# Two weight pieces with a semaphore per row block, an early first tile, and TensorE transposes for the last two tiles

### What is the reference?

```python
D_MODEL, BATCH, SEQ, CHUNK = 1024, 16, 4096, 64
FOX_HEADS, FOX_HEAD_DIM, RET_HEADS, RET_HEAD_DIM = 8, 64, 4, 128
u = rms_norm(h, pre_norm_gain[layer])
proj = jnp.einsum('bsd,de->bse', u, w_in[layer])            # 1024 x 4104
fq, fk, fv, fz, ff, rq, rk, rv, rz = jnp.split(proj, split_points, axis=-1)
f_logit = ff + fox_forget_bias[layer]
fox = forgetting_attention(fq, fk, fv, f_logit) * jax.nn.silu(fz)
ret = retention(rq, rk, rv) * jax.nn.silu(rz)               # group-normalised per head
mixed = jnp.concatenate([fox, ret], axis=-1)
out = jnp.einsum('bse,ed->bsd', mixed, w_out[layer])
h = h + rms_norm(out, post_norm_gain[layer])
```

### What was edited?

W is cut into two pieces instead of four: all retention columns with the forget logits, and all fox columns. Each row block of a piece has its own semaphore; VectorE scales a block when it lands, and TensorE waits block by block. GpSimd issues both pieces at the start, the first ahead of its memsets. The first tile of x is loaded ahead of the constants, which come in a new order, and the broadcast post-norm gain `g2` is loaded later, ahead of the first reload of x. In iteration 1 all fox projections, the second `wscale` and `wohalf` are moved behind the other stages. The last two mixed tiles are transposed by TensorE and copied to SBUF by VectorE, the last one into `uT[0]` so that it needs no free `mixT`; in the last iteration but one of the plan (`TP + 2`) the remaining attention steps and these transposes stand first. `ORDER` is a new order for all iterations.

```diff
+
+COLD_M = 2
-W_PIECE = {"rq": 0, "rk": 0, "rv": 1, "rz": 1, "fq": 2, "fk": 2, "fv": 3, "fz": 3}
-W_COLS = [(2048, 3080), (3080, 4104), (0, 1024), (1024, 2048)]
+
+W_PIECE = {"rq": 0, "rk": 0, "rv": 0, "rz": 0, "fq": 1, "fk": 1, "fv": 1, "fz": 1}
+W_COLS = [(2048, 4104), (0, 2048)]
...
 ORDER = """
-wscale B 0 / ff B / gn cb / load_cs b / f_add B / rq a 0 / load c / rq a 1 / rot_q a / load_cs a / radd_q a / rot_k a /
-square c / fz ca 0 / fz ca 1 / tanh_f ca / gate_f ca / rk a 0 / rk a 1 / mt e / lf B / fz cb 0 / fz cb 1 / rstd c / radd_k a /
-gate_f cb / rv a 0 / tanh_f cb / wscale B 1 / rt a / rv a 1 / rz a 0 / rz a 1 / rvs a / tanh_r a / xn c / xt c / gate_r a /
-csum B / out0 e 0 / out0 e 1 / osq0 e / og0 e / cumsum B / out1 e 0 / out1 e 1 / osq1 e / og1 e / mt f / load d / sc a / Sd a /
-orstd e / wscale B 2 / fqk0 B 0 / kv a / st a / fqk0 B 1 / fqk0_out B / ro a / oret a / stb a / post e / rq b 0 / rq b 1 /
-out0 f 0 / out0 f 1 / rot_q b / radd_q b / store e / rk b 0 / rk b 1 / reload f / bn a / gr a / rot_k b / osq0 f / out1 f 0 /
-out1 f 1 / radd_k b / og0 f / rt b / osq1 f / gn a / og1 f / rv b 0 / rv b 1 / rvs b / rz b 0 / post f / rz b 1 / orstd f /
-rstd d / tanh_r b / gate_r b / fqk1 B 0 / square d / fqk1 B 1 / kv b / store f / fqk1_out B / reload e+ / sc b / Sd b / st b /
-fqk2 B 0 / wscale B 3 / fqk2 B 1 / xn d / fqk2_out B / xt d / ro b / oret b / stb b / fqk3 B 0 / fqk3 B 1 / bn b / gr b /
-fv a 0 / fv a 1 / fv_out a / fv b 0 / fv b 1 / fv_out b / fqk3_out B / wohalf B
+wscale B 0 / ff B / gn cb / load_cs b / f_add B / rq a 0 / load c / rq a 1 / rot_q a / load_cs a / square c / radd_q a /
+rot_k a / fz ca 0 / fz ca 1 / tanh_f ca / gate_f ca / rstd c / rk a 0 / rk a 1 / mt e / lf B / fz cb 0 / fz cb 1 / radd_k a /
+gate_f cb / rv a 0 / tanh_f cb / rt a / rv a 1 / rz a 0 / rz a 1 / rvs a / tanh_r a / xn c / xt c / gate_r a / csum B /
+out0 e 0 / out0 e 1 / osq0 e / og0 e / cumsum B / out1 e 0 / out1 e 1 / Sd a / osq1 e / mt f / load d / sc a / orstd e /
+og1 e / wscale B 1 / fqk0 B 0 / fqk0 B 1 / fqk0_out B / ro a / kv a / stb a / post e / oret a / rq b 0 / st a / rq b 1 /
+out0 f 0 / out0 f 1 / rot_q b / radd_q b / store e / bn a / reload f / rk b 0 / rk b 1 / gr a / osq0 f / out1 f 0 / radd_k b /
+out1 f 1 / og0 f / rv b 0 / rot_k b / rv b 1 / rt b / osq1 f / gn a / og1 f / rvs b / post f / orstd f / rz b 0 / rz b 1 /
+tanh_r b / gate_r b / fqk1 B 0 / rstd d / square d / kv b / reload e+ / fqk1 B 1 / store f / fqk1_out B / sc b / Sd b / st b /
+fqk2 B 0 / fqk2 B 1 / fqk2_out B / xn d / ro b / oret b / stb b / fqk3 B 0 / fqk3 B 1 / bn b / gr b / fv a 0 / xt d / fv a 1 /
+fv_out a / fv b 0 / fv b 1 / fv_out b / fqk3_out B / wohalf B
...
+        if it == 1:
+            second = ("fqk0", "fqk1", "fqk2", "fqk3", "fqk0_out", "fqk1_out", "fqk2_out", "fqk3_out", "fv", "fv_out", "wohalf")
+            late = [x for x in here if x[0] in second or (x[0] == "wscale" and x[2] == 1)]
+            here = [x for x in here if x not in late] + late
...
+        if it == TP + 2:
+            here = [x for x in here if x[0] == "mt"] + [x for x in here if x[0] != "mt"]
+            while early > 0:
+                att_step(None)
+                early -= 1
...
-        if (stage == "xt" and g < COLD_X) or (stage == "rt" and g < COLD_R):
+        if (stage == "xt" and g < COLD_X) or (stage == "rt" and g < COLD_R) or (stage == "mt" and g >= NG - COLD_M):
...
-        w_in = [sem(f"w_in{k}") for k in range(4)]
+        w_in = [[sem(f"w_in{k}_{kc}") for kc in range(8)] for k in range(2)]
+        g2_in = sem("g2_in")
...
         def sp_program(e):
+            e.dma_start(out=xin[:, :], in_=x_d[0:128, :]).then_inc(x_in, 16)
             e.dma_start(out=ident[:, :], in_=ident_d[:, :]).then_inc(const_in, 16)
+            e.dma_start(out=g1t[:, :], in_=g1t_d[:, :]).then_inc(const_in, 16)
+            e.dma_start(out=fbt[:, :], in_=bcast_ap(fb_d, [[0, 128], [1, FOX_HEADS]])).then_inc(const_in, 16)
+            e.dma_start(out=triu[:, :], in_=triu_d[:, :]).then_inc(const_in, 16)
+            e.dma_start(out=rdec[:, :], in_=rdec_d[:, :]).then_inc(const_in, 16)
             e.dma_start(out=maskneg[:, :], in_=mask_d[:, :]).then_inc(const_in, 16)
-            e.dma_start(out=triu[:, :], in_=triu_d[:, :]).then_inc(const_in, 16)
             e.dma_start(out=dT[:, :, :].rearrange("p a b -> p (a b)"), in_=dT_d[:, :]).then_inc(const_in, 16)
-            e.dma_start(out=rdec[:, :], in_=rdec_d[:, :]).then_inc(const_in, 16)
-            e.dma_start(out=g1t[:, :], in_=g1t_d[:, :]).then_inc(const_in, 16)
-            e.dma_start(out=g2t[:, :], in_=bcast_ap(g2_d, [[0, 128], [1, D_MODEL]])).then_inc(const_in, 16)
-            e.dma_start(out=fbt[:, :], in_=bcast_ap(fb_d, [[0, 128], [1, FOX_HEADS]])).then_inc(const_in, 16)
...
                 elif stage == "reload":
+                    if g == 0:
+                        e.dma_start(out=g2t[:, :], in_=bcast_ap(g2_d, [[0, 128], [1, D_MODEL]])).then_inc(g2_in, 16)
...
-                elif stage == "mt":
+                elif stage == "mt" and g < NG - COLD_M:
...
-                    if g < 2:
-                        e.wait_ge(w_ready[W_PIECE[stage]], 1)
                 for kc in range(4 * half, 4 * half + 4):
+                    if g == 0:
+                        e.wait_ge(w_ready[W_PIECE[stage]], kc + 1)
...
+                elif stage == "mt" and g >= NG - COLD_M:
+                    e.wait_ge(mulf_done, 4 * (g // 2 + 1))
+                    e.wait_ge(gn_done, g + 1)
+                    cold_transposes(stage, g, mixed[:, g % 4, :])
...
-                    if g == 0:
-                        e.wait_ge(w_ready[0], 1)
                     for r in range(2):
                         for kc in range(8):
+                            if g == 0 and r == 0:
+                                e.wait_ge(w_ready[0], kc + 1)
...
-                        if g == 0:
-                            e.wait_ge(w_ready[2], 1)
                     c0 = COL["fq" if c < 2 else "fk"] + ((c % 2) * 2 + part) * 128
                     for kc in range(8):
+                        if g == 0:
+                            e.wait_ge(w_ready[1], kc + 1)
...
-                        e.wait_ge(mt_in, 16 * (g + 1))
+                        if g >= NG - COLD_M:
+                            e.wait_ge(cold_taken, cold["mt", g] + 1)
+                        else:
+                            e.wait_ge(mt_in, 16 * (g + 1))
                         if g == 0:
                             e.wait_ge(wo_ready, 1)
                     for kc in range(4 * part, 4 * part + 4):
-                        m = e.matmul(pj[b][:, :], lhsT=mixT[:, kc, :], rhs=WO[:, kc, half * 512:(half + 1) * 512],
+                        m = e.matmul(pj[b][:, :], lhsT=mixT[:, kc, :] if g < NG - 1 else uT[0][:, kc, 0:128], rhs=WO[:, kc, half * 512:(half + 1) * 512],
...
+                elif stage == "mt" and g >= NG - COLD_M:
+                    k = cold[stage, g]
+                    e.wait_ge(cold_full, k + 1)
+                    if g == NG - 1:
+                        e.tensor_copy(out=uT[0][:, :, 0:128], in_=cold_bank(k)).then_inc(cold_taken, 1)
+                    else:
+                        wait_full(e, "out1", g - 1)
+                        e.tensor_copy(out=mixT[:, :, :], in_=cold_bank(k)).then_inc(cold_taken, 1)
...
                 elif stage == "wscale":
                     if g > 0:
                         continue
-                    e.wait_ge(w_in[part], 128)
                     lo, hi = W_COLS[part]
                     for kc in range(8):
-                        t = e.tensor_scalar(out=W[:, kc, lo:hi], in0=W[:, kc, lo:hi], scalar1=g1t[:, kc:kc + 1], scalar2=None, op0=ALU.mult)
-                    t.then_inc(w_ready[part], 1)
+                        e.wait_ge(w_in[part][kc], 16)
+                        e.tensor_scalar(out=W[:, kc, lo:hi], in0=W[:, kc, lo:hi], scalar1=g1t[:, kc:kc + 1], scalar2=None, op0=ALU.mult).then_inc(w_ready[part], 1)
...
                 elif stage in ("og0", "og1"):
                     half = int(stage[2])
+                    if g == 0:
+                        e.wait_ge(g2_in, 16)
...
-                    e.dma_start(out=W[:, kc, lo:hi], in_=win_d[kc * 128:(kc + 1) * 128, lo:hi], max_dma_last_dim=4128).then_inc(w_in[k], 16)
+                    e.dma_start(out=W[:, kc, lo:hi], in_=win_d[kc * 128:(kc + 1) * 128, lo:hi], max_dma_last_dim=4128).then_inc(w_in[k][kc], 16)
+            load_weights(0)
             e.memset(negh[:, :], -0.5)
             e.memset(VA[:, :, :, 64:65].rearrange("p a b c -> p (a b) c"), 1.0).then_inc(pool_init, 1)
             reset_state()
-            load_weights(0)
-            e.wait_ge(const_in, 16 * 8)
+            load_weights(1)
+            e.wait_ge(const_in, 16 * 7)
             e.wait_ge(pool_init, 1)
...
-                    if g == 0:
-                        load_weights(1)
-                    elif g == 1:
-                        load_weights(2)
```

(21 more changed lines are left out.)

### Where does the old version spend its time?

One profiled execution on the slowest core, in us unless ns is written; L12 is line 12 of the kernel. 1 busy time (PEld: TensorE's weight loads), 2 busy tenths in 40 slices (PEclk: granted clock), 3 DMA queues, 4 the chain that ended last, 5 costly groups with the idle time before them and its releaser, 6 DMA issues.

```text
span 2163.8 us, 62029 instructions; the slowest of 8 cores (2139.5 to 2163.8 us)
## 1 busy us (share of the span) xinstructions
PE 2015.1 (93%) x21168; PEld 1177.3 (54%) x21168; DVE 990.5 (46%) x2224; ACT 1437.4 (66%) x1888; POOL 1331.7 (62%) x2158
## 2 busy tenths in 40 slices
PE   1499999999999999999999999999999999999976
PEld 0255555555555665565565555555556565655643
DVE  1456555555444443343346665555454444433411
ACT  0023455667778788888884455667677788888884
POOL 4244566666666776667675556666667667766653
PEclk9778899999999999999999999999999999999987
DMA  9933333433332332332234444443333232321102
GB/s 127 115 75 91 91 91 91 92 91 79 67 87 58 82 81 56 58 77 56 53 77 96 96 102 101 92 82 86 84 87 86 58 68 71 83 50 44 50 12 78
DMA packets 240491, 169.05 MB, mean 78 GB/s; under 512 B 201920, under 2 KB 210240, under 8 KB 240192
## 3 DMA queue, kind: packets, MB, share of 16 engines
q1 hardware_dynamic: 234432, 154.59, 31.3%
q0 software_dynamic: 5760, 10.50, 4.7%
HBM read 93.24 MB, written 33.55 MB: 59 GB/s over the span
## 4 chain that ended last, share of the span: by engine, by line
PE 86%; DMA 3%; issue 3%; DVE 3%; ACT 2%; POOL 2%; SPq 0%; DVEq 0%; POOLq 0%; ACTq 0%
PE pj L429 32%; PE pS L447 15%; PE pO L471 13%; PE pj L512 11%; PE pj L560 10%; PE pS L452 2%; DMA W<-w_in 2%; DMA xin<-x 1%; ACT PT L613 1%; POOL VS L866 1%; DVE QT L754 1%; PE pj L543 1%; PE pj L535 1%; PE pj L500 1%; PE pj L544 1%
## 5 line engine op out<-in xcount | busy, mean ns | idle before, releaser
L613 ACT ACTIVATE PT<-pS 128x1024 bf16<-128x1024 f32 (+1 forms) x1088 | 1069.8, 998 | 414.0 <-PE pS L447 322.8
L866 POOL TENSOR_TENSOR VS<-VA,w 128x260 bf16<-128x260 bf16 x1088 | 675.9, 641 | 236.8 <-PE pO L471 127.7
L429 PE MATMUL pj<-W,uT 128*128 128x512 bf16 x3072 | 777.5, 388 | 23.6 <-DVE W L671 15.4
L471 PEld LDWEIGHTS pO<-VS,PT 128*128 128x128 bf16 x8448 | 396.2, 98 | 232.0 <-issue 101.4
L471 PE MATMUL pO<-VS,PT 128*128 128x65 bf16 x8448 | 446.8, 194 | 33.3 <-ACT PT L613 13.4
L429 PEld LDWEIGHTS pj<-W,uT 128*128 128x128 bf16 x3072 | 263.8, 99 | 368.3 <-issue 166.6
L447 PE MATMUL pS<-QT,KT 64*128 64x256 bf16 (+1 forms) x4352 | 422.9, 273 | 0.0
L512 PE MATMUL pj<-uT,W 128*128 128x256 bf16 x2048 | 268.8, 278 | 20.7 <-DVE W L671 10.2
L560 PE MATMUL pj<-WO,mixT 128*128 128x512 bf16 x1024 | 265.0, 390 | 8.5 <-DMA mixT<-mixed 8.5
L512 PEld LDWEIGHTS pj<-uT,W 128*128 128x128 bf16 x2048 | 190.1, 99 | 71.1 <-issue 47.1
L641 DVE TENSOR_TENSOR t_cos<-pj,cst 128x512 f32<-128x512 f32 x128 | 88.2, 689 | 265.5 <-PE pj L429 246.0
(11 more groups left out here) (76 smaller groups left out, 1784.4 us busy)
## 6 DMA issues: line engine op xcount, KB each, us to landing
xin<-x SPq DMA_DIRECT2D x64, 512.0 KB, 5.0
xres<-x SPq DMA_DIRECT2D x64, 512.0 KB, 5.6
y<-o_sb SPq DMA_DIRECT2D x64, 512.0 KB, 3.8
W<-w_in POOLq DMA_DIRECT2D x24, 256.0 KB, 28.5
cst<-cossin SPq DMA_DIRECT2D x64, 64.0 KB, 4.2
W<-w_in POOLq DMA_DIRECT2D x8, 258.0 KB, 16.3
WO<-w_out POOLq DMA_DIRECT2D x8, 256.0 KB, 54.8
mixT<-mixed SPq DMA_TRANSPOSE x64, 3.1
```

The source lines that it names most:

```text
L429: m = e.matmul(pj[b][:, :], lhsT=uT[(g // 2) % 2][:, kc, (g % 2) * 128:(g % 2 + 1) * 128], rhs=W[:, kc, COL[stage]:COL[stage] + 512], star ...
L471: m = e.matmul(pO[:, o:o + 65], lhsT=PT[:, k % N_PT, hh, c0:c0 + 128], rhs=VS[:, k % N_VS, x, hh, :], start=(jj == 0 and x == 0 and r == 0 ...
L613: e.activation(out=PT[:, g % N_PT, :, 0:n], in_=pS[g % 2][:, :, 0:n], func=AF.Exp, scale=0.125).then_inc(pt_full, 1)
L866: e.tensor_tensor(out=VS[:, g % N_VS, :, :, :], in0=VA[:, 2 * jj:2 * jj + 2, 2 * hp:2 * hp + 2, :], in1=bcast_ap(w[:, 2 * jj, 2 * hp:2 * h ...
```

### What were the times without the change?

| what | value |
|---|---|
| median of 3 runs | 2152.82 us (2151.47 to 2153.05) |
| the profiled execution: time, span | 2165.35 us, 2163.8 us |
| spans of the cores | 2139.5 to 2163.8 us |
| granted TensorE clock of the cores (mean) | 0.971 to 0.987 |
| TensorE matmul busy | 2015.1 us (93%) |
| ScalarE busy | 1437.4 us (66%) |
| GpSimd busy | 1331.7 us (62%) |
| VectorE busy | 990.5 us (46%) |
| mean DMA rate | 78 GB/s |
| DMA in the chain that ended last | 3% |

### What did the forecast say?

The prediction took TensorE to bound the kernel between its two ends (busy 2015.1 of 2163.8 us). Savings of 6 us at the start, 0 in the middle and 1 at the end gave 2152.8 - 7 = 2146 us, range 2135 to 2157.

### Did it help?

Run time went down by 1.5%.

The change takes the kernel from a median of 2152.1 us to 2120.1 us (2118.6 to 2121.9 in four runs): a ratio of 0.9851, 95% interval 0.9834 to 0.9868, about 32 us or 1.5%.

A forecast was written before the change was run, and what follows sets the result against it.

The forecast's parts named there:

- the three terms: Savings counted for the whole kernel: start 6 us, middle 0 give or take 6 us, end 1 us.
- two pieces move the same bytes, so the load phase can't shrink by much: Start: DMA engines full to about 112 us, so the load phase was estimated to shrink by only 5 us.
- the 37.01 us of one weight piece: Start: the chain was said to wait 37.01 us for one weight piece, with first attention scores at 119.02 us.
- the wait for WO that was to hold VectorE near 110 us: Start: `wohalf` closes iteration 1 on VectorE and waits for WO near 110 us, plus about 3; 6 us of 9 counted.
- The fox projections, counted on as the work that could move earlier: Start: fox columns there near 92 us, fox projections ending near 110 us, where before work ran up to 119 us.
- the new order only shifts small stalls and counts 0, give or take 6 us: Middle: the new order shifts small stalls in some 32 iterations, counted as 0, give or take 6 us.
- The strongest case against the forecast: Middle: new order costs each of 32 iterations 0.5 us, 16 us in all, giving 2162 us; chance of slower 0.14.
- the first transpose: End: tile 62's 3.06 us transpose becomes eight TensorE transposes (1.01 us) and a copy of about 1 us, saving 1 us.
- The last tile's transpose: End: no longer behind the out projection (6.29 us), but output still waits for the 3.74 us store freeing `o_sb`; saves nothing.

### Why was the prediction too small by a factor of more than four?

The forecast was 2146 us, 7 us faster, in the range 2135 to 2157. The kernel took 2120 us. The direction was right; the three terms, for the start, the middle and the end of the run, were 6, 0 and 1 us, and the medians of the eight cores show 15.7, 14.5 and 2.8. The start is the time to the first attention step, the middle runs from the first step of pair 1 of tiles to that of pair 31, and the end from the last step on.

**The main causes, as measured.** About half of the 32 us comes from the start, most of it from a faster weight load, and about half from the new order of stages in the steady state. With the order of before put back alone, the kernel took 2137.4 us and the middle 1880.1 us instead of 1865.5. With the new order put alone into the kernel before, it took 2137.7 us and the middle 1865.3 us. With the weight load made slow again, the attention started at 130.5 us instead of 105.2, and the kernel took 2142.3 us.

**Start: the step that failed is "two pieces move the same bytes, so the load phase can't shrink by much".** The load was read as bound by bytes because the DMA engines were full. They were full of slow packets: W and WO took 102.9 us of all sixteen engines before and 62.3 us after on core 0, for the same 10.50 MB in the same sizes of about 2 KB. W is stored in rows of 4104 floats. The old pieces read a quarter of each row, for all 1024 rows, and came back for the next quarter long after; the new ones read half of each row. Cutting the new transfers into quarters of a row again changed nothing when the two quarters of a row block were issued one behind the other (2118.8 us, 0.19 us per packet). With all left quarters ahead of all right ones, the same transfers took 0.29 us per packet. So the pace hangs on the order in which a row's slices are read, not on the width of a transfer. Why the memory answers so was not measured. The Trainium skill, "DMA: Bandwidth & Descriptors", section "Latency and other measured facts", reports copies that slow down at large power-of-two row pitches (103 GB/s at 4 MiB, 214 with that pitch padded by 4 KiB), and calls aliasing of memory channels between lock-stepped streams an inference. The pitch here is 4104 x 4 = 16,416 bytes and no power of two, so the case differs; no run here shows the mechanism.

**Start: the load's pace did not work through the wait for weights.** The forecast took the 37.01 us of one weight piece on the chain for the wait. They count from its issue to its landing; VectorE itself sat idle for weights only 0.5 to 5.7 us per core. With the load made slow again in the changed kernel it waited for no weight on any core. There GpSimd stood still for 16.3 to 18.1 us while it issued the load, so the first tile's norm came at 38.7 us instead of 23.5, and the next tile of x and a rotary table landed later. From that norm to the first attention step the kernel before took 95.6 us, the changed one 82.1 and the one with the slow load 92.0. By these medians I estimate that about 10 us of the start's gain hang on the pace of the load, and some 4 on the rest of the new start. The two wider pieces, the semaphores per row block and the earlier issue of the second piece were not tried by themselves, nor was the fast load alone in the kernel before.

**Start: the wait for WO that was to hold VectorE near 110 us did not come.** It followed from the load estimate. WO's last packet ended at 89.1 us on core 0 instead of 118.6, and VectorE halved WO with no wait (101.3 us on core 5, against a 1.08 us wait before 117.7). From about 50 us on (49.0 on core 5, 54.6 on core 0, where the rotary table has landed) the start is a chain of compute: retention of two tiles, 6.2 us of weight scaling on VectorE, the fox projections.

**Start: what carried little.** The fox projections, counted on as the work that could move earlier, may stand where the order has them: with that rule taken out the first step came at 107.9 us instead of 105.2, and the kernel took 2120.4 us. Loading the first tile ahead of the constants did not move its normalisation (23.5 us against 23.6 in the median of the cores). The last constant, dT, now loads among the weights and takes 19.7 us to land on core 0 instead of 3.4, and the engines wait for all constants first.

**Middle: the step that failed is that the new order only shifts small stalls and counts 0, give or take 6 us.** The trace before had 37.9 us of TensorE idle time in the middle on core 0, much of it on PSUM banks that VectorE had yet to empty; over the 30 pairs of that stretch this is 1.3 us per pair. After, 25.0 us were left. The strongest case against the forecast, an order that costs 0.5 us per iteration, had the size right and the sign wrong: the new order saved 14.5 us over the 30 pairs, 0.48 us each. That the sizes agree is chance, for the half microsecond was assumed and not read from a row. Which single move in the order saves how much was not tried. What the traces show is that TensorE's waits on VectorE's scaling of the output halves (`og`) fell from 6.6 to 1.6 us, those on its copies of the fox queries (to QT) from 12.6 to 7.6 us, and one on GpSimd's values for the attention (VS) went away (2.8 us).

**End: the first transpose was right; the last one and the clock were put at nothing.** One DMA transpose became 1.02 us of TensorE and a 0.70 us copy, nearly as forecast. The last tile's transpose was to save nothing, because its output waits for the store that frees `o_sb`. That held on the core whose chain had been read. On cores 0, 1, 6 and 7 of the kernel before, the chain runs through that transpose (3.10 us on core 0) and its 16 matmuls (6.53 us) instead of the store, and on no core of the changed kernel. The clock had no term. With the old end put back, the 16 output matmuls of the last tile but one took 6.36 us at a mean granted clock of 0.56 on core 0. In the changed kernel they took 5.20 us at 0.69, and those of the last tile 3.62 us at 1.00 instead of 4.99 at 0.72. The store between them was also shorter there, 3.02 us instead of 3.98, for a reason that no run shows. The end took 27.9 us with the old end and 25.2 us without.

### What carries over to other kernels?

- A full DMA queue does not say that bytes are the limit. Divide its time by its packets, and compare with another tensor in the same trace: on core 0 of the kernel before, WO's packets took 0.17 to 0.21 us and W's 0.31 to 0.44 (means of 512 in a row), in packets of the same 2 KB. That ratio hinted before the change that W's load could shrink.
- A long DMA row on a chain is a time from issue to landing. Look at the idle time of the engine that waits for it, and at what else shares the queue and its issuer.
- When a weight matrix is loaded by column pieces, try the slices of one row block one behind the other, or wider pieces; here both ran at 0.19 us per packet or less.
- An order of stages is worth what the idle time of the bounding engine allows, and the sign can't be read from the profile's shares. Go through its waits one by one (which bank, emptied by whom, at which place in that engine's order) in one steady iteration before putting it at zero.
- The chain of the slowest core is one core's. In the kernel before, four of the eight cores ended on another path.

### What did the runs show of the hardware that I had not expected?

- Packets of 2 KB from rows of 16,416 bytes, with WO's among them, took a mean of 0.19 us when the neighbouring slice was read next and 0.29 us when it was read a whole piece later.
- While the load drained slowly, its issuer stood still: GpSimd did nothing for 16.68 us after 28 of its 32 weight issues (core 5), and did not stop when the same number drained faster. Its compute work, the first tile's norm, went from 22.8 to 37.6 us. In the kernel before, it stood still for 6.66 us among the WO issues on the same core.
- The same 16 output matmuls took 6.36 us at a mean granted clock of 0.56 and 5.20 us at 0.69. The clock had fallen to 0.50, the lower of its two levels, some 3 us before the 5.11 us wait in front of them, so that wait did not start the fall.
